# Half of a layer's last down block loaded ahead of the expert phase, into the embedding's input buffer

## The chip, the cores and the metric

The kernel runs on one core of a Trainium2 chip. The metric is the device time of the program in microseconds (us), the median of several runs. Its parts are the engines TensorE (PE; its weight loads are PEld), VectorE (DVE), ScalarE (ACT), GpSimd (POOL) and SyncE (SP, which issues most of the transfers), and 16 DMA engines that bring data from device memory.

## What is computed

A trunk of two layers over 256 tokens of 1024 features, all in float32. Each layer has a mixer (layer 0 a gated linear recurrence, layer 1 attention over chunks with a shared K/V), a mixture of 32 experts, and an embedding of the layer's own input:

```python
for i in range(DEPTH):                       # DEPTH = 2
    ...
    x = x + mix
    x = x + hier_moe(rmsnorm(x, norm_ffn[i]), ...)      # top 1 of 4 groups, top 2 of its 8 experts
    x = x + (p[i] @ ple_w_proj[i]) * sigmoid(rmsnorm(x, norm_ple[i]) @ ple_w_gate[i])
return rmsnorm(x, final_norm)

# one expert, D = 1024, D_EXPERT = 512
hid = silu(xb @ w_gate[e]) * (xb @ w_up[e])
return hid @ w_down[e]
```

Each expert has three weight blocks of 512 x 1024 float32, 2.097 MB each: gate, up and down. All 32 experts of both layers are read, whatever the routing.

## The kernel before

**The ring.** Weights pass through `ring`, 8 slots of 16 KB a partition, one block of 2.097 MB a slot. In a layer's expert phase block k of a body (8 experts, `BODY_BLOCKS` = 24 blocks) goes to slot k % 8. `expert_slots(e)` says which slots hold an expert's gate, up and down block; gate and up always stand in neighbouring slots and come into one product. A layer has four bodies: three in a loop, and the last written out. The numbers k that the text names are those of a body.

**SP's queue.** SP issues all weight loads in the order of its program, and all land through one hardware queue. In a layer's expert phase (`experts` of SP) it first loads the eight blocks of `PREFETCH` = (5, 0, 1, 2, 7, 3, 6, 4), each as soon as what lay in its slot has been used. Behind slot 6 it loads gate and up of the layer's last expert (31) into `parked`, a buffer over tensors that are dead in the expert phase. Slot 4, the last, held the block `PROJ` (the embedding's projection); `wait_used` ties it to `proj_ps` >= 4 * layer + 4, the last of four products of the embedding. Then come the refills: block k + 8 is issued once block k has been used (`wait_read`: by `h_ps`, the gate/up product of its expert, or `y_ps`, the down product). In the last body k = 21 and 22, gate and up of expert 7 of the body (31 of the layer), are skipped since they are parked; k = 23 is its down block. `after_experts` then loads the blocks of the next phase, two gate blocks of `ple_w_gate` first.

**The embedding's buffers.** `p_tok` and `pT` (the layer's own input, by token and turned) and `sig` lie in `work` from 4096 to 6144. ACT fetches `p_tok` ahead of the expert phase, PE turns it, and the four products of `embedding(j, t)` (L1518 to L1525) read `pT`. `sig` is written only after the expert phase.

**One expert on PE** (`experts` of PE, L1554): the gate/up product (L1596, 64 instructions as the trace counts them), then a wait for `hidT_ready`, while ACT makes the silu (L773) and DVE the product with up (L1142) and its transpose (L1147); then the down product (L1612, 32 instructions). ACT and DVE copy its result to `y_sb` (L778, L1151). After four experts the scatter product (L1621) adds them to the residual in `acc`, and the gather product (L1567) makes the inputs of the next four.

**The end of a layer's expert phase.** ACT and DVE first split pieces 0 to 3 of the first gate block into a high and a low part (ACT L394, DVE L403, the call `low(dve, ("bc"[layer], 0), FIRST)` ahead of the wait for `scat_done`), then copy their halves of the residual out of `acc` (ACT L608, DVE L907), and PE turns both (L1299) for the gate products (L1360).

## Time and profile before

| | |
|---|---|
| median of 3 runs | 1298.13 us (1297.55 to 1302.13) |
| the profiled execution | 1297.17 us, span 1295.4 us |
| mean granted TensorE clock | 0.885 |
| PE busy | 890.0 us (69%) |
| DVE, ACT busy | 376.9 us (29%), 329.6 us (25%) |
| moved by DMA | 457.36 MB, 353 GB/s in the mean |

An engine's busy time is counted from instructions; a PE instruction's end is modelled. "Idle before <- releaser" on a row is how long the engine had stood still before it and what ended that. A DMA share of 1.00 means that all 16 engines moved data all the time. The median time of a weight load from its issue to its landing is 28 to 34 us in the expert phases, since several loads stand in the queue at once.

### The profile page before, as it was taken

What the parts mean: (1) busy time and instruction counts of PE and PEld (TensorE: products, weight loads), DVE (VectorE), ACT (ScalarE), POOL (GpSimd) and SP (SyncE); (2) the same over time, 40 slices, a digit from 0 to 9 for tenths busy, and PEclk for the clock granted to TensorE, in tenths of its full rate; (3) what the DMA queues carried; (4) which work ended last, traced back from release to release, by engine and by line L of the source; (5) the groups of instructions that cost most, each with busy time, mean ns of one, the idle gap of its engine ahead of it and who ended that gap; (6) DMA issues with size and microseconds to landing.
All of it is one profiled execution on the core that took longest, in us unless ns stands there. A gap on an engine that the chain in (4) does not pass through costs nothing.

```text
span 1295.4 us, 20718 instructions
## 1 busy us (share of the span) xinstructions
PE 890.0 (69%) x8789; PEld 605.7 (47%) x8789; DVE 376.9 (29%) x893; ACT 329.6 (25%) x692; POOL 13.3 (1%) x29
## 2 busy tenths in 40 slices
PE   7988986465566566565879779755755656365576
PEld 5977754233334233243669657433423334233345
DVE  5756532010112111111654564310111101110135
ACT  6654341010001001000755654200100110010026
POOL 1000000000000000000000000000000000000000
PEclk9989999797879788798979889997978879887898
DMA  9833689999999999999964335899999999999981
GB/s 352 296 143 130 229 362 428 427 424 429 427 427 424 427 427 427 427 426 403 359 216 163 130 130 208 348 427 427 429 428 429 429 429 429 429 427 427 426 348 49
DMA packets 58187, 457.36 MB, mean 353 GB/s; under 512 B 9321, under 2 KB 11905, under 8 KB 33537
## 3 DMA queue, kind: packets, MB, share of 16 engines
q1 hardware_dynamic: 55344, 453.37, 85.1%
q10 hardware_dynamic: 2768, 2.88, 0.8%
q8 instruction: 61, 1.00, 0.3%
q14 instruction: 14, 0.11, 0.0%
HBM read 455.19 MB, written 1.05 MB: 352 GB/s over the span
## 4 chain that ended last, share of the span: by engine, by line
PE 45%; DMA 41%; DVE 6%; ACT 4%; issue 2%; SPq 0%; DVEq 0%; ACTq 0%
DMA ring<-in_moe_w_up_dram 39%; PE pb L1596 11%; PE pb L1360 8%; PE pb L1340 7%; PE pb L1612 4%; PE pb L1567 4%; PE acc L1379 3%; PE acc L1621 3%; DMA ring<-in_ple_w_gate_dram 2%; DVE work L1142 1%; DVE work L1147 1%; ACT work L773 1%; DVE w_lo L403 1%; DVE hT_lo L924 1%; PE pb L1661 1%
## 5 line engine op out<-in xcount | busy, mean ns | idle before, releaser
L1596 PE MATMUL pb<-ring,work 128*32 128x256 f32 x3968 | 292.4, 459 | 245.5 <-DMA ring<-in_moe_w_up_dram 244.6
L1596 PEld LDWEIGHTS pb<-ring,work 128*32 128x32 f32 x3968 | 160.2, 131 | 371.9 <-issue 328.9
L1612 PE MATMUL pb<-ring,work 128*32 128x256 f32 x2048 | 123.8, 382 | 77.0 <-DVE work L1147 75.6
L1142 DVE TENSOR_TENSOR work<-work,pb 128x128 f32<-128x128 f32 x64 | 23.7, 371 | 514.2 <-ACT work L773 514.2
L773 ACT ACTIVATE work<-pb 128x128 f32<-128x128 f32 x64 | 17.7, 277 | 489.8 <-PE pb L1596 489.8
L403 DVE TENSOR_TENSOR w_lo<-ring,w_hi 128x512 fp32r<-128x512 f32 x176 | 114.8, 691 | 66.7 <-ACT w_hi L394 66.5
L1612 PEld LDWEIGHTS pb<-ring,work 128*32 128x32 f32 x2048 | 64.9, 109 | 135.8 <-DVE work L1147 78.2
L394 ACT ACTIVATE w_hi<-ring 128x512 fp32r<-128x512 f32 x176 | 104.4, 631 | 90.8 <-PE pb L1340 41.1
L778 ACT ACTIVATE work<-pb 32x256 f32<-32x256 f32 x128 | 47.7, 373 | 184.6 <-PE pb L1612 183.1
L1151 DVE COPY work<-pb 32x256 f32<-32x256 f32 x128 | 54.3, 424 | 136.0 <-PE pb L1612 135.2
L1621 PE MATMUL acc<-work 128*128 128x512 f32 x128 | 58.7, 601 | 17.3 <-DVE work L1151 17.3
L1360 PE MATMUL pb<-w_hi,hT_hi 128*128 128x512 f32 x160 | 64.2, 401 | 6.0 <-DVE hT_lo L924 2.8
L1567 PEld LDWEIGHTS pb<-work,hn 128*128 128x128 f32 x512 | 61.0, 196 | 14.9 <-issue 13.4
L1567 PE MATMUL pb<-work,hn 128*128 128x128 f32 x512 | 61.7, 280 | 6.0 <-issue 6.0
L1360 PE MATMUL pb<-w_lo,hT_hi 128*128 128x512 f32 x160 | 63.0, 394 | 0.0
L1360 PE MATMUL pb<-w_hi,hT_lo 128*128 128x512 f32 x160 | 63.0, 393 | 0.0
L1340 PE MATMUL pb<-hT_hi,w_hi 128*128 128x256 f32 x192 | 55.2, 287 | 4.8 <-ACT hn L674 2.9
L1340 PE MATMUL pb<-hT_hi,w_lo 128*128 128x256 f32 x192 | 55.1, 287 | 0.0
L1340 PE MATMUL pb<-hT_lo,w_hi 128*128 128x256 f32 x192 | 55.0, 286 | 0.0
L1137 DVE TENSOR_TENSOR work<-pb,gains 128x512 f32<-128x512 f32 x32 | 22.1, 692 | 89.9 <-PE pb L1567 89.9
L1621 PEld LDWEIGHTS acc<-work 128*128 128x128 f32 x128 | 23.0, 189 | 47.5 <-ACT work L778 24.5
L1340 PEld LDWEIGHTS pb<-hT_hi,w_hi 128*128 128x128 f32 x192 | 37.6, 196 | 5.8 <-ACT hn L674 3.0
(229 smaller groups left out, 916.3 us busy)
## 6 DMA issues: line engine op xcount, KB each, us to landing
ring<-in_moe_w_down_dram SPq DMA_DIRECT2D x64, 2048.0 KB, 28.4
ring<-in_moe_w_gate_dram SPq DMA_DIRECT2D x62, 2048.0 KB, 32.4
ring<-in_moe_w_up_dram SPq DMA_DIRECT2D x62, 2048.0 KB, 34.4
ring<-in_a_w_in_dram SPq DMA_DIRECT2D x7, 2048.0 KB, 16.9
ring<-in_ple_w_gate_dram SPq DMA_DIRECT2D x4, 2048.0 KB, 17.3
ring<-in_w_kv_dram SPq DMA_DIRECT2D x4, 2048.0 KB, 25.8
ring<-in_a_w_o_dram SPq DMA_DIRECT2D x2, 2048.0 KB, 18.8
parked<-in_moe_w_gate_dram SPq DMA_DIRECT2D x2, 2048.0 KB, 13.3
```

The source lines that it names most:

```text
L394: act.activation(w_hi[:, k % SPLIT_BUFS], piece(key, u), ACT.Copy).then_inc(hi_ready, 1)
L403: dve.tensor_tensor(w_lo[:, at], piece(key, u), w_hi[:, at].bitcast(F32), ALU.subtract).then_inc(lo_ready, 1)
L778: act.activation(y_sb[at:at + SLOTS, 256 * g:256 * g + 256], pb[SLOTS * g:SLOTS * g + SLOTS, 3, 0:256], ACT.Copy).then_inc(done[layer], 1)
L1142: dve.tensor_tensor(hid.rearrange("p (c a) -> p a c", c=COLS), silu.rearrange("p (a c) -> p a c", c=COLS), pb[:, 2, P:2 * P].rearrange("p ...
L1151: last = dve.tensor_copy(y_sb[at:at + SLOTS, 256 * g:256 * g + 256], pb[SLOTS * g:SLOTS * g + SLOTS, 3, 0:256])
L1340: last = pe.matmul(pb[:, banks[m // 2], SEQ * (m % 2):SEQ * (m % 2) + SEQ], w[:, P * m:P * m + P], x_t[:, c], start=c == 0 and m % 2 == 0 ...
L1360: last = pe.matmul(pb[:, banks[t], :], x_t[:, c, P * t:P * t + P], w, start=c == 0 and i == 0, stop=c == NC - 1 and i == 2)
L1379: last = pe.matmul(acc[:, t, BANK * m:BANK * m + BANK], x_t[:, c, P * t:P * t + P], w, start=False, stop=True, skip_group_check=True)
L1567: last = pe.matmul(pb[:, j, P * c:P * c + P], hn[:, t, 4 * j + c], pick[:, t].rearrange("p e s -> p (e s)"), start=t == 0, stop=t == NT - 1)
L1596: last = pe.matmul(pb[SLOTS * g:SLOTS * g + SLOTS, 2, 0:256], xg[:, c, at:at + SLOTS], both[:, :, cut:cut + P], start=c == 0, stop=c == NC ...
L1612: last = pe.matmul(pb[SLOTS * g:SLOTS * g + SLOTS, 3, 0:256], hidT[:, SLOTS * c:SLOTS * c + SLOTS], ring[:, s_down, cut:cut + 256], start= ...
L1621: last = pe.matmul(acc[:, t, BANK * j:BANK * j + BANK], pick_gT[:, P * t:P * t + P], y_sb[:, BANK * j:BANK * j + BANK], start=False, stop= ...
```

## The change

The layer's last down block (expert 31, 2.097 MB) is loaded in two halves. The first half, two of the four 4 KB rows that each partition holds, goes to `parked_down`, a view of `work` from 4096 to 6144 over `p_tok`, `pT` and `sig`; SP issues it right behind slot 4 of `PREFETCH`, after a wait for the last product that reads `pT`. The second half comes at the old place in the ring's order, as k = 23, into the second half of slot 7. PE's down product of that expert reads its first two chunks from `parked_down` and its last two from the ring, and waits for one more semaphore, `half_in`. Nothing of the computation changes.

```diff
--- before.py
+++ after.py
@@ -221,6 +221,7 @@
 
         p_tok = view(4096, 512).rearrange("p (t m) -> p t m", t=NT)
         pT = view(4608, 512).rearrange("p (k s) -> p k s", k=NT)
+        parked_down = view(4096, SLOT // 2)
         sig = view(5120, 1024).rearrange("p (t n) -> p t n", t=NT)
 
         bias = view(0, 4096).rearrange("p (h j) -> p h j", h=B_HEADS)
@@ -251,7 +252,7 @@
         landed = [sem(f"landed{s}") for s in range(RING)]
         moe_landed = [[sem(f"moe_landed{la}_{s}") for s in range(RING)] for la in range(2)]
         moe_freed = sems("moe_freed")
-        parked_in = sems("parked_in")
+        parked_in, half_in = sems("parked_in"), sems("half_in")
         out_done = sem("out_done")
         hi_ready, lo_ready, piece_used = sem("hi_ready"), sem("lo_ready"), sem("piece_used")
 
@@ -418,6 +419,14 @@
             def load(key, src):
                 sp.dma_start(slot_of(key, src), src).then_inc(landed[place[key][0]], 16)
 
+            def last_down(layer):
+                return moe_w_down[layer][EXPERTS - 1].rearrange("(p c) n -> p c n", c=D_EXPERT // P)
+
+            def load_half_parked(layer):
+                sp.wait_ge(proj_ps, 4 * layer + 4)
+                sp.dma_start(parked_down.rearrange("p (c n) -> p c n", n=D),
+                             last_down(layer)[:, 0:2]).then_inc(half_in[layer], 16)
+
             def load_expert(layer, i, k):
 
                 e = k // 3
@@ -462,6 +471,7 @@
                         load_expert(layer, 0, slot)
                         if slot == W_LO_SLOT:
                             load_parked(layer)
+                    load_half_parked(layer)
                     with sp.Fori(0, BODIES - 1) as i:
                         it = r * BODIES + i
                         for k in range(BODY_BLOCKS):
@@ -471,7 +481,11 @@
                         if k + RING in PARKED:
                             continue
                         wait_read(layer, r * EXPERTS + (EXPERTS - BODY_E), k)
-                        load_expert(layer, BODIES - 1, k + RING)
+                        if k + RING == BODY_BLOCKS - 1:
+                            sp.dma_start(ring[:, RING - 1, SLOT // 2:].rearrange("p (c n) -> p c n", n=D),
+                                         last_down(layer)[:, 2:4]).then_inc(moe_landed[layer][RING - 1], 16)
+                        else:
+                            load_expert(layer, BODIES - 1, k + RING)
                     sp.wait_ge(rounds_ready[layer], 1)
                     sp.reg_load(rounds, rounds_i[0:1, layer:layer + 1])
 
@@ -1580,9 +1594,10 @@
                     first = 3 * e % RING
                     k_of = {(first + n) % RING: 3 * e + n for n in range(3)}
                     at = SLOTS * (e % BATCH_E)
-                    both = ring[:, s_gate:s_gate + 2]
+                    both, down = ring[:, s_gate:s_gate + 2], [ring[:, s_down, D * c:D * c + D] for c in range(4)]
                     if k_of[s_gate] in resident:
                         both = parked
+                        down[0:2] = [parked_down[:, D * c:D * c + D] for c in range(2)]
                         pe.wait_ge(parked_in[layer], r * 32 + 32)
                     else:
                         here(s_gate, k_of[s_gate])
@@ -1598,6 +1613,8 @@
                                              start=c == 0, stop=c == NC - 1, tile_position=(0, SLOTS * g))
                     last.then_inc(h_ps[layer], 1)
                     pe.wait_ge(hidT_ready[layer], it * BODY_E + (e + 1))
+                    if k_of[s_gate] in resident:
+                        pe.wait_ge(half_in[layer], r * 16 + 16)
                     here(s_down, k_of[s_down])
                     if e % BATCH_E == 0:
                         pe.wait_ge(pgt_ready[layer], it * BATCHES + (b + 1))
@@ -1608,9 +1625,8 @@
 
                     for c in range(D_EXPERT // P):
                         for g in range(COLS):
-                            cut = D * c + 256 * g
                             last = pe.matmul(pb[SLOTS * g:SLOTS * g + SLOTS, 3, 0:256],
-                                             hidT[:, SLOTS * c:SLOTS * c + SLOTS], ring[:, s_down, cut:cut + 256],
+                                             hidT[:, SLOTS * c:SLOTS * c + SLOTS], down[c][:, 256 * g:256 * g + 256],
                                              start=c == 0, stop=c == D_EXPERT // P - 1,
                                              tile_position=(0, SLOTS * g))
                     last.then_inc(y_ps[layer], 1)
```

## Rows read from the trace of the kernel before

**Rows 1.** The page: its first line, the span of the profiled execution.

```profile
span 1295.4 us, 20718 instructions
```

**Rows 2.** One stretch: length, busy us per engine, granted clock, DMA share, GB/s.

```profile
190.00:590.00 400.00, 236.69 (x2918) 137.95 (x2918) 60.25 (x160) 38.73 (x96) 0.00 (x0) 0.85 1.01 427
```

**Rows 3.** The chain that ended last, layer 0: start us, us, what.

```profile
183.97 1.98 PE pb L1612 x32
...
564.11 29.05 DMA ring<-in_moe_w_up_dram
...
603.16 15.19 DMA ring<-in_ple_w_gate_dram
```

**Rows 4.** Timeline, tail of layer 0: start, us, engine, line, [idle before <- releaser].

```profile
603.10 3.66 PE L1596 MATMUL pb<-ring,work 128*32 128x256 f32 x64 [1.77 <-DMA ring<-in_moe_w_up_dram]
...
614.09 0.31 DVE L1147 STREAM_TRANSPOSE work<-work 128x128 f32<-128x128 f32 x1
...
614.46 1.93 PE L1612 MATMUL pb<-ring,work 128*32 128x256 f32 x32 [1.14 <-DVE work L1147]
616.46 0.77 ACT L778 ACTIVATE work<-pb 32x256 f32<-32x256 f32 x2 [2.81 <-PE pb L1612]
...
618.37 2.19 ACT L394 ACTIVATE w_hi<-ring 128x512 fp32r<-128x512 f32 x4 [1.15 <-DMA ring<-in_ple_w_gate_dram]
...
619.04 2.50 DVE L403 TENSOR_TENSOR w_lo<-ring,w_hi 128x512 fp32r<-128x512 f32 x4 [1.49 <-ACT w_hi L394]
...
621.18 1.02 ACT L608 ACTIVATE hn<-acc 128x1024 f32<-128x1024 f32 x1 [0.62 <-PE acc L1621]
621.57 1.23 DVE L907 COPY hn<-acc 128x1024 f32<-128x1024 f32 x1
```

**Rows 5.** Issues of L431 (k=20, k=23) from 579 to 603.5 us, time to landing.

```profile
L431 SPq DMA_DIRECT2D ring<-in_moe_w_down_dram x2: 328/328/328, 579.3 to 601.4; - x2
...
DMA to landing us min/median/max: 11.5/20.0/28.5
```

**Rows 6.** Timeline, tail of layer 1.

```profile
1252.02 1.93 PE L1612 MATMUL pb<-ring,work 128*32 128x256 f32 x32 [1.14 <-DVE work L1147]
...
1258.74 1.02 ACT L608 ACTIVATE hn<-acc 128x1024 f32<-128x1024 f32 x1 [0.86 <-PE acc L1621]
1258.88 1.23 DVE L907 COPY hn<-acc 128x1024 f32<-128x1024 f32 x1
```

**Rows 7.** The same two issues in layer 1, 1216 to 1240 us.

```profile
L431 SPq DMA_DIRECT2D ring<-in_moe_w_down_dram x2: 328/328/328, 1216.6 to 1239.3; - x2
...
DMA to landing us min/median/max: 11.0/19.9/28.8
```

**Rows 8.** Head of layer 0: issues of slot 4 and k=8, time to landing.

```profile
L431 SPq DMA_DIRECT2D ring<-in_moe_w_up_dram x1: 328/328/328, 175.2 to 175.2; - x1
...
L431 SPq DMA_DIRECT2D ring<-in_moe_w_down_dram x1: 348/348/348, 183.1 to 183.1; - x1
...
DMA to landing us min/median/max: 9.0/9.0/9.1
```

**Rows 9.** Head of layer 1: the same two issues.

```profile
L431 SPq DMA_DIRECT2D ring<-in_moe_w_up_dram x1: 328/328/328, 815.9 to 815.9; - x1
...
L431 SPq DMA_DIRECT2D ring<-in_moe_w_down_dram x1: 343/343/343, 823.6 to 823.6; - x1
...
DMA to landing us min/median/max: 8.0/8.0/8.1
```

**Rows 10.** Three stretches, columns as in rows 2: both heads, the gate blocks.

```profile
181.00:186.00 5.00, 3.85 (x76) 2.08 (x72) 0.71 (x3) 0.31 (x2) 0.00 (x0) 1.00 0.55 170
822.00:827.00 5.00, 3.85 (x76) 2.10 (x68) 1.19 (x4) 0.77 (x3) 0.00 (x0) 1.00 0.62 193
611.00:616.00 5.00, 3.86 (x74) 2.31 (x68) 0.68 (x2) 0.28 (x1) 0.00 (x0) 1.00 1.03 387
```

**Rows 11.** Waits, 615 to 800 us: who waited for whom, us, times, longest.

```profile
ACT w_hi L394 <- DMA ring<-in_ple_w_gate_dram: 1.1, 1, 1.1
```

## The prediction, made before the changed kernel was run

> **What bounds the kernel now.** I read the page first, then the chain of waits, and then only the head and the tail of the expert phases, since those are the two places that the change touches.
>
> The page gives a span of 1295.4 us [rows 1]. In the expert phase of layer 0 the DMA engines are full (a share of 1.01 at 427 GB/s over 400 us) while PE is busy for 237 of these 400 us [rows 2]. In the chain PE waits there for the landing of gate and up blocks of the ring, 29.05 us in the last long wait [rows 3]. So every byte that has to land before the last such wait costs its full time, 2.097 MB a block / 427 GB/s = 4.91 us.
>
> The reader must see which block that wait is for. The expert phase loads its blocks in the order of k; the last body of a layer ends k=18 and 19 (gate and up of its expert 6), k=20 (down of expert 6), nothing for 21 and 22 (gate and up of expert 7 are parked), and k=23 (down of expert 7). The change takes bytes out of k=23 alone, that is, behind k=19. Whether k=23 is ever waited for is the whole question.
>
> In the tail of layer 0, expert 6's gate/up product starts at 603.10 and its releaser is a DMA [rows 4]. From there everything is PE's own chain: the down product of expert 7 starts at 614.46 and its 1.14 us of idle time are put down to DVE's transpose of hid, not to a transfer. k=20 and k=23 were issued at 579.3 and 601.4 and took 28.5 and 11.5 us to land (the blocks land in order) [rows 5]: 607.8 and 612.9. So k=23 is there 614.46 - 612.9 = 1.6 us before it is used. In layer 1 the same product starts at 1252.02, k=23 lands at 1239.3 + 11.0 = 1250.3, 1.7 us ahead [rows 6, 7]. The block that the change halves is early in both layers.
>
> **The change part by part.**
>
> *The tail, k=23.* Its second half is 1.049 MB, at 427 GB/s 2.46 us instead of 4.91. It is still issued after the down product of expert 5 (601.4), so it lands about 2.4 us earlier, and PE's next need for it stays at 614.46. Worth nothing by itself: what hides the block is expert 6's and 7's own work. If that cover (1.6 us) were gone, the gain would be what the wait then is.
>
> *The tail, what follows k=23 in the queue.* The next phase's first gate block stands behind k=23 in the queue. In the chain its 15.19 us wait comes up as a DMA piece [rows 3], which looks like a prize. The timeline shows the size of it. ScalarE starts to split the block at 618.37, VectorE's four low parts fill it from 619.04 until 621.54, and only then can VectorE copy its half of the residual (L907, 621.57); ScalarE, which waits only for the scatter product, copies its half at 621.18 [rows 4]. PE's transposes wait for both. With the block 2.4 us earlier, ScalarE splits it right after its last copy of y (616.46 + 0.77, so at about 617.25 instead of 618.37, 1.1 us earlier [rows 4]), VectorE is done at about 620.4, and L907 starts with the scatter's end, at 621.18: 0.39 us won. In layer 1 the two copies start at 1258.74 and 1258.88 [rows 6]: 0.14 us won. Behind that PE's products run without a transfer to wait for, so this passes on. Sum 0.53 us.
>
> *The head, the added transfer.* load_half_parked waits for proj_ps at 4*layer+4. Slot 4, the last of PREFETCH, already waits for the same count (its block before was PROJ, which wait_used ties to proj_ps 4 or 8), so the wait adds nothing. The issue costs SP about 0.33 us, as the loads around it do [rows 8], and SP then has nothing to issue until 183.1 (823.6 in layer 1), the first refill, k=8, which waits for expert 0's product [rows 8, 9]. The bytes are the question, since they now stand ahead of k=8. The slot-4 block, issued at 175.2, lands 9.0 us later, at 184.2; k=8, issued at 183.1, lands after 9.1 us, at 192.2 [rows 8]. Between them the engines ran dry: 181 to 186 us moved only 170 GB/s [rows 10], a shortfall of 5 x (427 - 170) / 427 = 3.0 us of transfer. In layer 1 it is 5 x (427 - 193) / 427 = 2.7 us [rows 10]. The half needs 2.46 us at 427 GB/s, and 2.71 us at the 387 GB/s of the gate blocks with their short rows [rows 10]; its rows are contiguous runs of 8 KB, so I take 2.46. It fits in both gaps.
>
> By landings: with the half queued behind slot 4, k=8 can land at the earliest at 184.2 + 2.46 + 4.91 = 191.6, against 192.2 today; in layer 1 at 815.9 + 8.1 + 2.46 + 4.91 = 831.4 against 823.6 + 8.0 = 831.6 [rows 8, 9]. So the half delays nothing. It could even help a little: k=8 would no longer meet an empty queue, and what is left of the shortfalls, 0.5 and 0.3 us, would then come back, passed on one to one since the phase is bound by transfers. The bounds of this unknown are 0 and 0.8 us in sum; I take 0.4, the middle, since the rows show an empty-queue start only and no full one. Should the half come at the slowest rate and gain nothing, the stream would be late by at most 0 to 0.1 us. Expert 1's gate/up product, which reads slot 4, starts only after expert 0's down product, which ends at 183.97 + 1.98 = 185.95 [rows 3], 1.8 us after the block's landing, and expert 3 then waits for transfers again, so a slot 4 that is slightly held up is hidden too.
>
> The Trainium skill (DMA: Bandwidth & Descriptors, Anatomy of one DMA) gives a DMA a fixed cost of about 2.0 us besides its bytes at 436 GB/s, which speaks against splitting one block in two; by it the half would take an estimated 4.4 us. In the loaded queue the trace shows no such cost (k=20 and k=23 land 5.1 us apart).
>
> *PE.* One more wait, on half_in, long satisfied, between hidT_ready and the down product. Bounds: 0, and the 0.06 us that PE now takes from the transpose's end (614.09 + 0.31) to its product with three further waits between [rows 4]. I take 0.02 us a layer, 0.04 in all. The down product reads half of its weights at other addresses; instructions and shapes are the same.
>
> **Sum.** -0.39 - 0.14 - 0.4 + 0.04 = -0.9 us. The profiled execution took 1297.17 us about a span of 1295.4, 1.0 us under the median of 1298.13; against the median I predict 1297.2. Less than 0.5% (6.5 us) can't be told from no change in this kernel, so I call this no change.
>
> **Rivals.**
>
> *A, the full gain.* If the end of the expert phase followed the last byte of the stream, each layer would win 2.46 us, 4.9 in all, 1293.2. For it: the phase runs at the full rate, and a gate block stands in the chain. Against it: k=23 is 1.6 and 1.7 us early, and the stream up to k=19 carries as many bytes as before. 6 in 100.
>
> *B, slower: the half displaces the refills.* It decides when the half ends after k=8's first bytes could have moved, that is from a gap under 2.46 us. If the gap is of no use (the engines that finish last have almost none: slot 4 landed at 184.2, over a microsecond after k=8 was issued), every block of the layer is up to 2.46 us late, k=19 among them: 4.9 - 0.5 = +4.4, 1302.5. Against it: the shortfalls above are means over all 16 engines, and k=8 landed 8 us after slot 4, not 4.9. 8 in 100.
>
> *C, a middle case.* The half costs an own start-up. Slot 4's load, issued to a nearly empty queue, took 9.0 us to land, 4.1 more than its bytes need [rows 8]. If some 1.5 us of that stayed exposed a layer, k=19 would be 1.5 us late each time, +3.0 - 0.5 = +2.5, 1300.6. The skill's fixed cost leads here too: an estimated 4.4 us against gaps of 3.0 and 2.7 leaves 1.4 and 1.7, 1300.7. 8 in 100.
>
> *D, nothing at all.* Neither L907 nor the stream moves, 1298.1. 12 in 100.
>
> **How the numbers follow.** The forecast holds 66 in 100, with 1296.8 to 1297.7 as its own bounds before the spread of the measurement. The runs before lie between 1297.55 and 1302.13. A range of 1294.8 to 1301.0 takes in the forecast, C and D, and leaves out A and B (14 in 100) and some of the spread. Faster by over 0.5% (below 1291.6) would need more than A: 2 in 100. Slower by over 0.5% (above 1304.6) would need more than B: 4 in 100. Within: 94.
>
> **What would show it.** In the profile after, k=8 should land near 191.6 to 192.2 and 831.4 to 831.6, and the shortfall of 181 to 186 us should have shrunk to about 0.5 us. k=19's product should start at 603.1 less at most 0.5. The half of k=23 should land near 610.4, over 4 us ahead of its product, with DVE still its releaser. The gate block's wait should be gone from the chain, and L907 should start with L608. If instead k=8 lands after 193, B or C holds; if L1621 starts over 2 us earlier, A holds. The prediction is wrong if a later stage (the qkv projections, with the bias load among their transfers) depended on the gate and w_q blocks' time; but from 615 to 800 us the one wait for a transfer is ScalarE's 1.1 us for the gate block [rows 11].

## The result, and the profile after

The changed kernel took 1302.47 us, the median of 22 runs (1298.19 to 1306.52); the kernel before, run beside it on the same chip, 1298.24 (22 runs, 1294.40 to 1302.48). The ratio is 1.0032, with a 95% interval of 1.0022 to 1.0042: slower by 4.2 us (2.9 to 5.5). That is inside the 0.5% that the forecast called no change, but it isn't the forecast: -0.9 us was expected, and 1302.47 lies above the range's end of 1301.0.

The page of the changed kernel has the span, 3.6 us longer than in [rows 1] (the profiled execution took 1300.76 us), and, new here, the line of queue 8, over which the instructions are fetched:

```profile
span 1299.0 us, 20722 instructions
q8 instruction: 70, 1.15, 0.4%
```

The same queue on the page of the kernel before (packets, MB, share of the 16 engines):

```profile
q8 instruction: 61, 1.00, 0.3%
```

**Start with the tail**, since it came out as forecast. Its timeline in layer 0, against [rows 4] (L1596 is now L1611, L1147 is L1161, L1612 is L1628, L394 is L395, L608 is L622, L907 is L921), and the end of layer 1, against [rows 6]:

```profile
605.76 3.66 PE L1611 MATMUL pb<-ring,work 128*32 128x256 f32 x64 [1.60 <-DMA ring<-in_moe_w_up_dram]
...
616.79 0.31 DVE L1161 STREAM_TRANSPOSE work<-work 128x128 f32<-128x128 f32 x1
617.45 1.07 PE L1628 MATMUL pb<-work 128*32 128x256 f32 x16 [1.43 <-DVE work L1161]
...
619.44 0.77 ACT L792 ACTIVATE work<-pb 32x256 f32<-32x256 f32 x2 [3.09 <-PE pb L1628]
620.24 2.19 ACT L395 ACTIVATE w_hi<-ring 128x512 fp32r<-128x512 f32 x4
...
624.17 1.02 ACT L622 ACTIVATE hn<-acc 128x1024 f32<-128x1024 f32 x1 [1.73 <-PE acc L1637]
624.17 1.23 DVE L921 COPY hn<-acc 128x1024 f32<-128x1024 f32 x1 [0.77 <-PE acc L1637]
...
1244.14 3.66 PE L1611 MATMUL pb<-ring,work 128*32 128x256 f32 x64 [1.64 <-DMA ring<-in_moe_w_up_dram]
...
1262.53 1.02 ACT L622 ACTIVATE hn<-acc 128x1024 f32<-128x1024 f32 x1 [1.74 <-PE acc L1637]
1262.53 1.23 DVE L921 COPY hn<-acc 128x1024 f32<-128x1024 f32 x1 [0.77 <-PE acc L1637]
```

ScalarE's wait for the gate block is gone: L395 follows L792 at once. The two copies of the residual start together, where VectorE's came 0.39 and 0.14 us behind. Two things are worse. The down product now starts 0.35 us after the transpose's end (616.79 + 0.31), where it took 0.06; its idle time is 1.43 us and not 1.14. And expert 6's gate/up product, the last that waits for the stream, starts at 605.76 and 1244.14 instead of 603.10 and 1240.64 (in layer 1 the line of the kernel before is shown below): 2.7 and 3.5 us late. The loss was there before the tail began.

```profile
1240.64 3.66 PE L1596 MATMUL pb<-ring,work 128*32 128x256 f32 x64 [1.39 <-DMA ring<-in_moe_w_up_dram]
```

**So to the head.** First the half's two issues (layer 0 and layer 1), then the first three refills of each layer in the changed kernel: k=8 (down), k=9 (gate), k=10 (up), each group followed by the times from issue to landing, which belong to the three in that order (the half's are 11.2 us in layer 0 and 10.2 in layer 1; the row of k=9 is left out):

```profile
L427 SPq DMA_DIRECT2D work<-in_moe_w_down_dram x2: 432/436/439, 177.0 to 816.0; - x2
...
DMA to landing us min/median/max: 10.2/10.7/11.2
...
L440 SPq DMA_DIRECT2D ring<-in_moe_w_down_dram x1: 348/348/348, 184.2 to 184.2; - x1
L440 SPq DMA_DIRECT2D ring<-in_moe_w_up_dram x1: 333/333/333, 187.1 to 187.1; - x1
DMA to landing us min/median/max: 10.8/15.2/17.7
...
L440 SPq DMA_DIRECT2D ring<-in_moe_w_down_dram x1: 343/343/343, 823.3 to 823.3; - x1
L440 SPq DMA_DIRECT2D ring<-in_moe_w_up_dram x1: 332/332/332, 826.2 to 826.2; - x1
DMA to landing us min/median/max: 10.4/15.3/17.9
```

The same for the kernel before, whose issues of k=8 are in [rows 8, 9]:

```profile
L431 SPq DMA_DIRECT2D ring<-in_moe_w_up_dram x1: 333/333/333, 186.0 to 186.0; - x1
DMA to landing us min/median/max: 9.1/13.4/16.0
...
L431 SPq DMA_DIRECT2D ring<-in_moe_w_up_dram x1: 332/332/332, 826.5 to 826.5; - x1
DMA to landing us min/median/max: 8.0/13.6/16.1
```

k=8 landed at 184.2 + 10.8 = 195.0 and at 823.3 + 10.4 = 833.7. The forecast was 191.6 to 192.2 and 831.4 to 831.6, and it named k=8 after 193 as the mark of rivals B or C. The measure that I use from here on is the time from k=8's issue to k=10's landing, since it doesn't depend on when the phase began: before 186.0 + 16.0 - 183.1 = 18.9 and 826.5 + 16.1 - 823.6 = 19.0 us, after 187.1 + 17.7 - 184.2 = 20.6 and 826.2 + 17.9 - 823.3 = 20.8. That is 1.7 and 1.8 us late within three blocks. In layer 0 this and k=8's own issue, 1.1 us later than before (last section), make up the late product. In layer 1 they don't: k=8 was issued 0.3 us earlier, k=10 landed 1.5 us late, and 2.0 us more were lost between there and 1244.14. That second loss is taken up under instruction fetches.

The rate shows where the 1.7 us lie. Windows of both kernels, columns as in [rows 2], the changed one first, against [rows 10] for its first and third line:

```profile
181.00:186.00 5.00, 3.85 (x76) 2.08 (x72) 0.68 (x2) 1.34 (x2) 0.00 (x0) 1.00 1.00 406
186.00:190.00 4.00, 4.00 (x80) 2.44 (x76) 0.84 (x2) 0.75 (x2) 0.00 (x0) 1.00 0.91 326
822.00:827.00 5.00, 3.85 (x72) 2.08 (x68) 1.50 (x4) 1.03 (x3) 0.00 (x0) 1.00 0.96 372
827.00:830.00 3.00, 2.56 (x48) 1.30 (x40) 0.10 (x2) 0.28 (x1) 0.00 (x0) 1.00 0.94 355
190.00:590.00 400.00, 241.94 (x2930) 139.31 (x2918) 60.53 (x160) 39.10 (x97) 0.00 (x0) 0.85 1.01 427
```

```profile
186.00:190.00 4.00, 3.36 (x64) 1.76 (x56) 1.08 (x3) 1.00 (x3) 0.00 (x0) 1.00 1.01 430
827.00:830.00 3.00, 2.87 (x56) 1.44 (x46) 0.34 (x1) 0.32 (x2) 0.00 (x0) 1.00 1.02 437
```

The gap no longer shows: 406 and 372 GB/s where 170 and 193 had moved. But behind it the refills ran at 326 and 355 GB/s, where they had run at 430 and 437. From 190 us on both kernels run at 427 GB/s and nothing is made up. Two things limit this reading. In layer 0 the stretches aren't at the same point of the work, as slot 4 and k=8 were issued 1.4 and 1.1 us later in this execution. And the gap of the kernel before wasn't all empty. Its second part, right behind k=8's issue at 183.1, is a slow start in which the DMA engines counted as busy and moved 270 GB/s:

```profile
182.00:184.00 2.00, 0.85 (x20) 0.28 (x13) 0.68 (x2) 0.28 (x1) 0.00 (x0) 1.00 0.07 25
184.00:186.00 2.00, 2.00 (x40) 1.23 (x44) 0.03 (x1) 0.03 (x1) 0.00 (x0) 1.00 1.01 270
```

So the kernel before had an empty queue and a slow start of the refills. In the changed kernel the emptiness is gone, and a slow start is still there, now behind the half.

### The profile page after: what moved, and what is told of

It reads as the page before. It is cut to its first block, busy times and chain, and to the rows that moved or that the text cites. A ratio compares the mean times of both kernels' runs of the same rounds, so it can differ in the third digit from the quotient of the medians.

```text
span 1299.0 us, 20722 instructions
## 1 busy us (share of the span) xinstructions
PE 890.9 (69%) x8789; PEld 605.1 (47%) x8789; DVE 376.9 (29%) x893; ACT 330.4 (25%) x692; POOL 15.3 (1%) x29
## 4 chain that ended last, share of the span: by engine, by line
PE 47%; DMA 40%; DVE 6%; ACT 4%; issue 3%; SPq 0%; DVEq 0%; ACTq 0%
DMA ring<-in_moe_w_up_dram 40%; PE pb L1611 11%; PE pb L1374 8%; PE pb L1354 7%; PE pb L1628 5%; PE pb L1581 4%; PE acc L1637 4%; PE acc L1393 3%; DVE work L1156 1%; DVE work L1161 1%; ACT work L787 1%; PE pb L1537 1%; DVE hT_lo L938 1%; DVE work L1165 1%; PE pb L1677 1%
## 5 line engine op out<-in xcount | busy, mean ns | idle before, releaser
L1611 PE MATMUL pb<-ring,work 128*32 128x256 f32 x3968 | 291.9, 458 | 242.8 <-DMA ring<-in_moe_w_up_dram 242.5
L1611 PEld LDWEIGHTS pb<-ring,work 128*32 128x32 f32 x3968 | 159.9, 131 | 369.4 <-issue 325.7
L1628 PE MATMUL pb<-ring,work 128*32 128x256 f32 x2016 | 123.7, 385 | 76.0 <-DVE work L1161 72.2
L1628 PEld LDWEIGHTS pb<-ring,work 128*32 128x32 f32 x2016 | 64.4, 110 | 134.6 <-DVE work L1161 73.4
L395 ACT ACTIVATE w_hi<-ring 128x512 fp32r<-128x512 f32 x176 | 104.8, 632 | 86.8 <-PE pb L1354 40.8
L792 ACT ACTIVATE work<-pb 32x256 f32<-32x256 f32 x128 | 47.8, 374 | 188.1 <-PE pb L1628 186.5
L1581 PEld LDWEIGHTS pb<-work,hn 128*128 128x128 f32 x512 | 62.4, 200 | 18.8 <-issue 18.2
```

The source lines that it names most:

```text
L395: act.activation(w_hi[:, k % SPLIT_BUFS], piece(key, u), ACT.Copy).then_inc(hi_ready, 1)
L792: act.activation(y_sb[at:at + SLOTS, 256 * g:256 * g + 256], pb[SLOTS * g:SLOTS * g + SLOTS, 3, 0:256], ACT.Copy).then_inc(done[layer], 1)
L1581: last = pe.matmul(pb[:, j, P * c:P * c + P], hn[:, t, 4 * j + c], pick[:, t].rearrange("p e s -> p (e s)"), start=t == 0, stop=t == NT - 1)
L1611: last = pe.matmul(pb[SLOTS * g:SLOTS * g + SLOTS, 2, 0:256], xg[:, c, at:at + SLOTS], both[:, :, cut:cut + P], start=c == 0, stop=c == NC ...
L1628: last = pe.matmul(pb[SLOTS * g:SLOTS * g + SLOTS, 3, 0:256], hidT[:, SLOTS * c:SLOTS * c + SLOTS], down[c][:, 256 * g:256 * g + 256], sta ...
```

## The experiments

There were three theories at the outset. The half in front of the refills delays them, by its bytes, by a cost of its own or by its place in the queue. The new wait costs PE time. The tail gains as forecast. Where only the profiled execution was timed, the text says so; single times of one kernel differ by several us, so such a run is used for its trace.

**Head alone, tail alone, wait alone** (each against the kernel before). The head with its load, and a wait for it at the phase's end:

```diff
+                    load_half_parked(layer)
                     with sp.Fori(0, BODIES - 1) as i:
...
+                    pe.wait_ge(half_in[layer], r * 16 + 16)
                 return rounds
```

> The kernel before, with the early half transfer added and nothing taken away: k = 23 still comes whole, and the down product reads all of it from the ring. Theory 1 (the head pays): from the issue of k=8 to the landing of k=10 it takes 20.6 to 20.8 us in both layers, as in the changed kernel, against 18.9 and 19.0 before; +1.7 to 1.8 us a layer, so the whole is 3.5 us slower (ratio 1.0027), as slow as the changed kernel or slower, since the 0.5 us of the tail is not won. Theory 2 (the loss comes from the product that reads two places, and its wait): 18.9 to 19.0 us, ratio 1.000.

Measured: 1301.61 us, ratio 1.0025 (1.0009 to 1.0041), +3.2 us; k=8's issue to k=10's landing 19.6 and 19.7 us. Most of the loss is in the head alone. (In this group the kernel before had 1298.39 us, 29 runs, and each of the three variants 12 runs.)

The tail alone: the last block's second half only is loaded, and the kernel computes with what the slot held in the first half, so this part of the down product is left out of the load, not out of PE's work:

```diff
-                        load_expert(layer, BODIES - 1, k + RING)
+                        if k + RING == BODY_BLOCKS - 1:
+                            sp.dma_start(ring[:, RING - 1, SLOT // 2:]..., ...[:, 2:4]).then_inc(...)
+                        else:
+                            load_expert(layer, BODIES - 1, k + RING)
```

> The kernel before, with k = 23 loaded only in its second half and no early transfer; the down product of the last expert reads whatever lay in the first half of the slot, so 1 MB a layer is left out of the computation. Theory 1: the head is as before (18.9 to 19.0 us), DVE's copy of the residual starts with ScalarE's in both layers (0.39 and 0.14 us won), ratio 0.9996. If the end of the stream had been the bound (rival A), 4.9 us faster, ratio 0.996.

Measured: 1296.59 us, ratio 0.9987 (0.9972 to 1.0003). The interval holds the forecast -0.5 us and can't prove it; the timeline shows the mechanism. Its two copies in layer 0:

```profile
619.60 1.02 ACT L612 ACTIVATE hn<-acc 128x1024 f32<-128x1024 f32 x1 [1.74 <-PE acc L1625]
619.60 1.23 DVE L911 COPY hn<-acc 128x1024 f32<-128x1024 f32 x1 [0.77 <-PE acc L1625]
```

They start together, and in layer 1 too (1255.44). The full gain of 4.9 us (rival A) would be a ratio of 0.9962, outside the interval.

The wait alone, on a semaphore that is already there and on the value that the phase has waited for before:

```diff
+                    if k_of[s_gate] in resident:
+                        pe.wait_ge(parked_in[layer], r * 32 + 32)
                     here(s_down, k_of[s_down])
```

> The kernel before, with one more wait on PE between the wait for hidT and the last expert's down product, on a semaphore that was satisfied long ago. If the further wait is what makes PE's product start 0.35 us behind the transpose in the changed kernel (0.06 before), the idle time before this product is 1.4 us here too, +0.29 us a layer; if the two addresses are what costs, it stays at 1.14. Theory 3 (the changed PE code is fetched more often in layer 1): 70 instruction fetches on queue 8 instead of 61, and a landing pace in layer 1 that is 1 to 2 us longer over the phase, ratio 1.0010 to 1.0020; else 61 fetches and ratio 1.0004.

Measured: 1299.67 us, ratio 0.9999 (0.9982 to 1.0017). The down product in layer 1:

```profile
1254.23 0.31 DVE L1147 STREAM_TRANSPOSE work<-work 128x128 f32<-128x128 f32 x1
1254.60 1.72 PE L1614 MATMUL pb<-ring,work 128*32 128x256 f32 x28 [1.14 <-DVE work L1147]
```

The idle time is 1.14 us as before, so this additional wait costs nothing; that theory failed. What costs 0.29 us is what the changed kernel has at its wait:

```profile
L1617 PEldq FUSED_REGOPS  x2: 37/37/37, 617.1 to 1255.5; - x2
```

The parked blocks' value r * 32 + 32 had been waited for ahead of the gate/up product; r * 16 + 16 is new at line 1617. A register operation of PE's sequencer stands on this line at the transpose's end (617.1), with the matmul behind it. The reading is that the sequencer computes the value there; the next group tests it by moving the wait.

**The half ahead of slot 4.** Two kernels with the changed kernel's bytes, in another order; the second also puts the wait ahead of expert 7's gate/up product:

```diff
-                    load_half_parked(layer)
...
+                        if slot == PREFETCH[-1]:
+                            load_half_parked(layer)
                         load_expert(layer, 0, slot)
```

> The changed kernel with the early half issued ahead of slot 4's block instead of behind it, so that a whole block stands in front of k=8; the same bytes. If the short transfer right in front of k=8 is what disturbs its start, k=8's issue to k=10's landing goes back to about 19 us. If the 1 MB itself pushes the refills back, it stays at 20.6 to 20.8.

```diff
                         pe.wait_ge(parked_in[layer], r * 32 + 32)
+                        pe.wait_ge(half_in[layer], r * 16 + 16)
...
-                    if k_of[s_gate] in resident:
-                        pe.wait_ge(half_in[layer], r * 16 + 16)
```

> The changed kernel with both findings so far applied: the early half stands ahead of slot 4's block, and PE waits for half_in ahead of the gate/up product of the last expert instead of between it and the down product. Theory: k=8's issue to k=10's landing 18.2 to 19.0 us, idle time before the last down product 1.14 us again (1.43 in the changed kernel). What is left is 0.5 us of tail won and the instruction fetches: 61 on queue 8 gives ratio 0.9996, 70 gives 1.0012, 79 gives 1.003. If the head's cost was something else, 1.003 whatever the fetches.

The refills of the first of the two, both layers:

```profile
L440 SPq DMA_DIRECT2D ring<-in_moe_w_down_dram x1: 347/347/347, 182.6 to 182.6; - x1
L440 SPq DMA_DIRECT2D ring<-in_moe_w_up_dram x1: 332/332/332, 185.5 to 185.5; - x1
DMA to landing us min/median/max: 8.3/13.3/15.8
...
L440 SPq DMA_DIRECT2D ring<-in_moe_w_down_dram x1: 342/342/342, 822.6 to 822.6; - x1
L440 SPq DMA_DIRECT2D ring<-in_moe_w_up_dram x1: 333/333/333, 825.5 to 825.5; - x1
DMA to landing us min/median/max: 8.3/13.1/15.6
```

18.7 and 18.5 us from k=8's issue to k=10's landing: the loss is gone, with every byte still ahead of k=8 (slot 4 now lands at 185.8, over a microsecond later than in [rows 8], and it does no harm, as forecast). So it isn't the bytes that displace the refills: rival B's mechanism falls. The one execution of this kernel here took 1300.58 us all the same; it was timed later. The other kernel gave 18.4 and 19.2 us, and its down product with the hoisted wait:

```profile
1244.26 3.66 PE L1613 MATMUL pb<-ring,work 128*32 128x256 f32 x64 [1.31 <-DMA ring<-in_moe_w_up_dram]
...
1255.64 1.07 PE L1628 MATMUL pb<-work 128*32 128x256 f32 x16 [1.14 <-DVE work L1162]
```

1.14 us again, with the two addresses of the changed kernel still in place: they cost nothing, and hoisting takes the register step off the path. Timed, 12 runs: 1296.31 us against 1298.05 (17 runs), ratio 0.9980 (0.9962 to 0.9998).

**Slot 4 in halves** (the order of half_before_slot4, and slot 4's block as two transfers; expert 1 waits for the first of them too), to see whether any short transfer in front of k=8 does it:

```diff
+                            sp.dma_start(ring[:, slot, 0:SLOT // 2], src[:, 0:SLOT // 2]).then_inc(first_part[layer], 16)
+                            sp.dma_start(ring[:, slot, SLOT // 2:], src[:, SLOT // 2:]).then_inc(moe_landed[layer][slot], 16)
```

> The kernel with the early half ahead of slot 4, and slot 4's own block in two transfers of 1 MB with 8 KB rows, so that again a transfer of 1 MB in 8 KB rows stands right in front of k=8, with the same bytes in all. If such a short transfer in front of k=8 is what disturbs its start, k=8's issue to k=10's landing is 19.6 to 20.8 us as in the two kernels that had one there; if it was the place of the parked half itself (its buffer, its rows in memory), 18.5 to 18.7 as with a whole block there.

Measured: 19.2 and 18.8 us; its one execution took 1297.75 us. That is at most 0.6 us in one layer: a short transfer last in the queue isn't enough by itself.

**What about the half matters?** Five runs, all with a short transfer behind slot 4. Four of them are the kernel before with such a transfer added or moved, and a wait for it; the fifth is the changed kernel itself. In the first, other rows of the block, which makes the packets 4 KB: `last_down(layer)[:, 0:4:2]`.

> The kernel before with the added early transfer behind slot 4, its 1 MB as rows 0 and 2 of each partition instead of 0 and 1, so in 4 KB runs instead of 8 KB; nothing reads it. If the number of packets in front of k=8 matters, k=8's issue to k=10's landing grows beyond the 19.6 and 19.7 us of the same kernel with 8 KB runs, to 20.5 or more; if not, it stays at 19.6 to 19.7.

The changed kernel once more:

> The changed kernel once more, to see what repeats from run to run. If instruction fetches belong to the code's layout, 70 on queue 8 and 20 in layer 1's refills again, and 400 us from k=10's landing to the product that waits for k=19 in layer 1; if they are chance, another number. If the head's cost belongs to the kernel, 20.6 and 20.8 us again from k=8's issue to k=10's landing; if part of it is chance, between 19.6 and 20.8.

The half from another tensor (half of expert 7's up block) into the same place:

```diff
-                             last_down(layer)[:, 0:2]).then_inc
+                             moe_w_up[layer][EXPERTS - 1].rearrange(...)[:, 0:SLOT // 2]...).then_inc
```

> The kernel before with an added early transfer of 1 MB in 8 KB runs behind slot 4, into the same buffer, but read from expert 31's up block instead of its down block; nothing reads it. If the half's source (the down tensor, from which k=8 reads too) is what slows the refills, k=8's issue to k=10's landing goes back to 18.2 to 19.0 us; if its place behind slot 4 is, it stays at 19.6 to 20.8.

No added byte: the second half of the parked up block is loaded behind slot 4 instead of with the first, and PE waits for it ahead of expert 7's gate/up product:

```diff
-                    sp.dma_start(parked[:, n], w[layer][EXPERTS - 1]...)
+                    cut = SLOT if n == 0 else SLOT // 2
+                    sp.dma_start(parked[:, n, 0:cut], w[layer][EXPERTS - 1]...[:, 0:cut])
...
+                sp.dma_start(parked[:, 1, SLOT // 2:], moe_w_up[layer][EXPERTS - 1]...[:, SLOT // 2:])
```

> The kernel before with the second half of the parked up block moved from ahead of slot 4 to behind it: no byte is added, and target and source are those of a parked load. Place theory: 19.6 to 20.8 us from k=8's issue to k=10's landing, as with the down half there; target theory (the embedding's buffer): 18.2 to 19.0.

A quarter block (0.5 MB) instead of the half: `last_down(layer)[:, 0:1]`.

> The kernel before with an added early transfer of 0.5 MB in 4 KB runs behind slot 4, half of what the changed kernel adds there; nothing reads it. If each byte beyond a small usable gap pushes the refills back (the half cost 1.6 of its 2.46 us, so the usable gap would be 0.9), the quarter costs 0.3 us and k=8's issue to k=10's landing is 18.8. If it is the disturbed start whatever the size, 19.6 to 20.1.

And, for the spread of the measure, the kernel before once more:

> The kernel before once more: 18.2 to 19.0 us from k=8's issue to k=10's landing in both layers, 61 instruction fetches on queue 8, 398.1 us from k=10's landing to the product that waits for k=19 in layer 1, if these belong to the kernel and not to the run.

All measured values of k=8's issue to k=10's landing, us, layer 0 and 1:

```
nothing put in:    before 18.9 19.0   before_again 18.8 18.9   wait_only 18.4 18.4
                   tail_only 18.4 18.2   half_in_stream 18.7 18.7            mean 18.6
behind slot 4:     after 20.6 20.8   after_again 19.6 19.9   after_padded 19.5 19.6
                   head_only 19.6 19.7   head_only_4k 20.7 20.5
                   head_other_source 19.3 19.8   parked_half_behind 19.2 19.9  mean 19.9
   a quarter:      head_quarter 19.5 19.4
ahead of slot 4:   half_before_slot4 18.7 18.5   half_first_wait_early 18.4 19.2
                   half_first_padded 18.4 18.8   half_first_timed_70 18.4 18.9
                   half_first_timed_79 18.5 18.5                              mean 18.6
slot 4 in halves:  19.2 18.8
```

What follows: Behind slot 4 all fourteen values of the half are at or above 19.2, with nothing put in all ten are at or below 19.0: 1.3 us a layer, and the first execution of the changed kernel was at the high end of it. The loss needs neither this source, nor this target, nor additional bytes (parked_half_behind has none and loads into another buffer), and it comes with rows of 4 KB as with rows of 8 KB. Whether the smaller rows add to it can't be told: 20.7 and 20.5 lie within what the changed kernel itself showed, 19.6 to 20.8. Nor is it settled whether the price grows with the size: a quarter costs 0.9 us, half the half's price would be 0.65. It is the place that decides: behind the last prefetch, ahead of the refill that waits for PE. (Single times: the five took 1300.86 to 1304.77 us; before_again took 1295.82, and the kernel before had taken 1300.67 beside it. The numbers above don't hang on them.)

**The same half inside the full stream** (issued just ahead of the last body's refills):

```diff
-                    load_half_parked(layer)
...
+                    load_half_parked(layer)
                     for k in range(BODY_BLOCKS - RING):
```

> The changed kernel with the early half issued in the middle of the refills, ahead of the last body's, where the queue is full. The head is as before: 18.2 to 19.0 us from k=8's issue to k=10's landing in both layers. If a byte among the refills costs its full transfer, the way from k=10's landing to the product that waits for k=19 grows by 2.46 us: 403.7 us in layer 0 (401.0 to 401.8 before) and 400.5 in layer 1 with 61 instruction fetches, 402.7 with 70. If a queue that never runs dry takes the half without loss, 401.2 and 398.1.

```profile
606.38 3.66 PE L1611 MATMUL pb<-ring,work 128*32 128x256 f32 x64 [0.94 <-DMA ring<-in_moe_w_up_dram]
...
1247.95 3.66 PE L1611 MATMUL pb<-ring,work 128*32 128x256 f32 x64 [0.89 <-DMA ring<-in_moe_w_up_dram]
```

k=10 landed at 202.7 and 847.3, so expert 6's product came 403.7 and 400.6 us later. In the kernel before it was 603.10 - 202.0 = 401.1 and 1240.64 - 842.6 = 398.0. The half costs 2.6 us there; its bytes at 427 GB/s are 2.46, and what is left is less than the 0.3 us by which this stretch differs between the profiles of layer 1 with 61 packets (the table further down). (Its one execution took 1304.57 us, against 1295.65 of the kernel before.) The Trainium skill (DMA: Bandwidth & Descriptors, Anatomy of one DMA) has about 2.0 us fixed besides the bytes for a transfer that GpSimd issues, mostly the time until its completion is reported; carried over to the half, which SP issues, that is an estimated 4.4 us. The trace shows that in a full queue no such part is added to the stream: it grew by 2.6 us. So a fixed cost of the half itself isn't what comes up behind slot 4 either.

**Instruction fetches.** In layer 1 the 2.0 us lost between k=10's landing and expert 6's product were still open. Over all profiles that time goes with the packets of queue 8 and with nothing of the change:

```
packets of queue 8 in all          61              70              79
of them during layer 1's refills   11 or 12        20 or 21        30
k=10 landed -> expert 6's product  398.0 to 398.3  400.1 to 401.0  402.9 to 403.7 us
```

(half_in_stream, which has its 2.46 us more, is left out; the second row counts from k=8's issue to expert 6's product.) Layer 0 always has 29 of them, and 401.0 to 401.4 us in fourteen of the eighteen profiles; four have 401.9 to 402.6, and why stays open. To see whether the code's length decides it, one kernel with the half ahead and the hoisted wait, and the changed kernel, each got one more wait in expert 1's code; and the two kernels with the half ahead were timed in five rounds:

```diff
+                        if e == 1:
+                            pe.wait_ge(const_ready, 5)
                         here(s_gate, k_of[s_gate])
```

> The early half ahead of slot 4 and the wait for it ahead of the gate/up product, and one more wait on PE, on a semaphore long satisfied, ahead of expert 1's gate/up product in every body; it changes the layout of PE's code only, as the kernel with slot 4 in halves did, which had 61 fetches. Fetch theory: 61 on queue 8 and 398.1 us in layer 1; timed 0.5 us faster than before (0.9996), and 2 us faster than the kernel with 70 of this call. If the fetches cost nothing in timed runs, the same as the kernel with 70.

> The same without that additional wait, timed once more: 70 fetches, 400.1 to 400.9 us. Fetch theory, if it holds in timed runs too: ratio 1.0012; if they cost nothing there: 0.9996; the 0.9980 of the first timing lies below both.

> The kernel with the half ahead of slot 4 and the wait at its old place, which had 79 fetches in its profile, now timed. Fetch theory: 4.7 us of fetches and 0.6 us of the register step less 0.5 us of tail, ratio 1.0037; if fetches cost nothing in timed runs: 1.0000.

> The changed kernel with the same additional wait ahead of expert 1's gate/up product. If it brings 61 fetches, the head and the register step are left: 2.7 + 0.6 - 0.5 = 2.8 us slower than before, ratio 1.0022, against 1.0032 of the changed kernel. If its fetches cost nothing in timed runs, 1.0032 again.

Measured, 12 runs each, against 1298.21 us (35 runs) of the kernel before beside them; the packets are those of the one profiled execution:

```
half_first_padded    1298.44  1.0008 (0.9990 to 1.0026)   70 packets
half_first_timed_70  1295.99  0.9992 (0.9970 to 1.0013)   61 packets (70 in the profile of half_first_wait_early)
half_first_timed_79  1297.66  0.9995 (0.9978 to 1.0012)   70 packets (79 in the profile of half_before_slot4)
after_padded         1301.66  1.0022 (1.0004 to 1.0041)   61 packets
```

One kernel has 70 packets in one execution and 61 in the next. So the number belongs to the execution, and the padding doesn't set it; the expected 61, 70 and 79 of three of these runs were misses. The same kernel with either number shows what goes with the packets. Layer 1 of half_first_timed_70, whose k=10 landed at 841.2, against 1244.26 and 843.3 of the same kernel above:

```profile
1239.25 3.66 PE L1613 MATMUL pb<-ring,work 128*32 128x256 f32 x64 [1.29 <-DMA ring<-in_moe_w_up_dram]
```

398.1 us with 61 packets, 401.0 with 70. The difference doesn't build up evenly. Counted from k=8's issue, the sixteenth refill of layer 1 landed at 82.5 us with 61 packets and at 82.8 with 70, the nineteenth at 97.5 and 100.4, and from there the distance is 2.9 to 4.1 us, 3.1 at the end. In between lie two additional packets, at 915.8 and 916.2 us, which took 1.8 and 2.2 us where most take 1.0 to 1.1. The stretches from 90 to 98 us behind k=8's issue, columns as in [rows 2], first with 61 packets, then with 70:

```profile
912.00:916.00 4.00, 4.00 (x24) 2.80 (x24) 0.06 (x1) 0.00 (x0) 0.00 (x0) 1.00 1.01 428
916.00:920.00 4.00, 4.00 (x58) 3.00 (x60) 1.32 (x2) 1.67 (x2) 0.00 (x0) 1.00 0.99 422
```

```profile
914.00:918.00 4.00, 1.97 (x5) 0.57 (x3) 0.00 (x0) 0.00 (x0) 0.00 (x0) 1.00 1.01 399
918.00:922.00 4.00, 1.60 (x8) 1.60 (x9) 0.00 (x0) 0.00 (x0) 0.00 (x0) 0.82 1.01 426
```

PE is busy for 3.57 us of 8 instead of all 8, and the transfers lose some 0.2 us of their rate (413 GB/s against 425 in the mean), much less than the 2.6 us by which the landings fall behind. The trace doesn't say on which of the 16 DMA engines a packet ran, so whether one of them fell behind with these two stays open.

The timed runs don't bear this price out. With the 79 packets of its first profile in every execution half_first_timed_79 should have been at 1.0037, with the 70 of its second at about 1.0018; it was at 0.9995 (0.9978 to 1.0012). So its executions can't all have paid that. The kernels whose PE code of the experts is untouched had 61 in all seven profiles; of the twelve profiles of the others, eight had 70 or 79. That is a hint that the change makes the additional fetches likelier, and not a proof: wait_only, with 70 in its profile, was no slower in 12 runs.

**The place, timed.** half_first_timed_79 and the changed kernel differ in the place of the half alone. They are at 0.9995 (0.9978 to 1.0012) and 1.0032 (1.0022 to 1.0042) of the kernel before, and the intervals don't touch. So the place shows in the whole time too, and not only between two events of a trace.

## Why the prediction was wrong

By its own steps:

- *What bounds the kernel, and that k=23 isn't waited for*: right. The half of k=23 was issued at 604.2, landed after 9.3 us at 613.5, and was needed at 617.45, where the releaser is DVE. The forecast landing, 610.4 on the time axis of before, is 613.4 with the 3.0 us by which the down product moved.
- *The tail, -0.39 and -0.14*: right. The two copies start together in both layers, in the changed kernel and in tail_only, and ScalarE's split starts 0.03 us after its last copy (619.44 + 0.77).
- *The half fits the gap, displaces nothing*: there is room for its bytes, since nothing is lost with the half ahead of slot 4 (18.6 us against 18.6). Behind slot 4, where the change puts it, it did delay the refills.
- *The head, -0.4 us with bounds of 0 and -0.8*: this is the term that failed. It measured +1.3 us a layer, 2.6 in all. The rows had an empty-queue start only. The prediction took it that a start behind the half could only be better, turned "at the earliest" (191.6) into what would happen, and so bounded a behaviour that no row showed on one side. It also counted the whole shortfall of 181 to 186 us as room, with the slow start in it. The landings say what happens. In the changed kernel slot 4, the half and k=8 landed at 185.7, 188.2 and 195.0: the half ended 2.5 us behind slot 4, just its bytes, but k=8 came 6.8 us behind the half, 1.9 more than its own 4.9. In layer 1 it was 823.7, 826.2 and 833.7, 2.6 more. Before, k=8 had come 8.0 and 7.6 us behind slot 4 [rows 8, 9]. In half_before_slot4 it came 5.1 and 6.1 us behind it. So behind the half much of the slow start stayed, and the half's bytes came on top.
- *PE, 0.02 us a layer*: mis-sized. It was 0.29 us a layer, 0.58 in all, and not for one more wait, which is free in wait_only, but for the register step in front of this one. I had priced the waits of [rows 4], which have no such step at that place.
- *D and A*: refuted by the tail's rows. *B*, +4.4 us, came nearest to the measured number but is refuted as a mechanism. *C*, a start-up of about 1.5 us a layer that stays exposed and 1300.6 us, is what the profiles show in size; in its reason, an own start-up of the half, it is not borne out, since the same half costs nothing ahead of slot 4 and its bytes alone inside the stream.

The new sum is 2.6 + 0.58 - 0.53 = +2.7 us, a ratio of 1.0020, plus 2 to 3 us in executions with nine additional instruction fetches. Measured were +4.2 (2.9 to 5.5) for the changed kernel and +2.9 (0.5 to 5.3) for after_padded, which differs from it by one wait. The sum is just under the first interval and inside the second. The rest of about 1.5 us in the first stays open: it may be fetches, but no timed run shows them.

Open too is why a short transfer at this place makes the refills start unevenly. The rate behind it shows the slow start, and the variants show that it needs neither additional bytes nor this source, target or size of rows; slot4_in_halves, which also has a short transfer last and loses at most 0.6 us in one layer, is against "short and last" as the whole reason. A full block behind slot 4 wasn't tried.

No version beats the kernel before for certain. The best is the half ahead of slot 4 with the wait hoisted: 0.9980 (0.9962 to 0.9998), again 0.9992 (0.9970 to 1.0013), and 1.0008 (0.9990 to 1.0026) with the padding, where the rows promise the tail's 0.5 us, a ratio of 0.9996.

## What to carry to other kernels

A gap in the DMA engines' work isn't all free room, since part of the missing rate can be the slow start of the transfer behind it. Check not only that the added bytes fit but how that transfer starts, and if the order is free, put the small transfer ahead of the last big one, and not between it and a refill that waits for compute. When only one side of a behaviour is in the trace (here a start from an empty queue), the other side gets a bound on both signs. Put waits on computed values ahead of work that takes long anyway, so that the register step isn't on the path from one engine's result to the next one's start.

## What the runs showed of the hardware

- The place of a 1 MB transfer decides its price: nothing ahead of the last prefetch (18.6 us against 18.6), 2.6 us inside a full stream (its bytes are 2.46), 1.3 us in the time of the following refills when it stands between the last prefetch and the first refill, although the gap there holds its bytes.
- Instruction fetches go with lost time in a stream that fills the DMA engines: in the profiles of this case there are 61, 70 or 79 packets of 16 KB (1.00 MB / 61), not always the same number for one kernel. With nine more of them a phase bound by transfers is 2 to 3 us longer, where their 147 KB at 427 GB/s would be 0.35 us; where two came together, PE stood still too. The Trainium skill (Runtime: NRT & Kernel Launch, Instruction fetch mechanics) says that each sequencer fetches 16 KiB blocks over its own DMA queue and that this is mostly hidden. The trace agrees on the size of the packets; in these profiles the additional ones weren't hidden (398.1 against 401.0 us).
- One more wait ahead of a matmul cost nothing where its value had been used before (idle time 1.14 us with and without it). A wait with a register step of the sequencer in front of it cost 0.29 us on the path (1.43 us) and nothing when hoisted (1.14 us).
- Spans of single profiles don't carry differences of this size: the changed kernel's layer 0 product was 2.7 us late, of which 1.1 us was k=8's issue, after a granted clock of 0.57 at 172 to 176 us where it had been 1.00; and the same 2.7 us were gone by layer 1, where k=8 was issued 0.3 us earlier than before. The clock between the layers was higher in this execution (0.66 and 1.00 against 0.59 and 0.83 in the two stretches of 10 us from 656 us), which fits but wasn't tested. Times relative to an issue carry such differences better: 18.2 to 19.0 us over ten values.
